# A hybrid mixer and mixture-of-experts layer: no scatters in the first expert pair, output weights loaded in quarters, the router's order and the token layout changed

### What is the reference?

```python
def reference(x, ...):
    xn = rmsnorm(x, norm1_scale)
    x = x + hybrid_mixer(xn, ...)      # attention (16 heads) and an RG-LRU, merged by gates, then @ w_out
    xn = rmsnorm(x, norm2_scale)
    x = x + moe_ffn(xn, ...)           # top 4 of 32 experts
    return rmsnorm(x, final_norm_scale)

def hybrid_mixer(...):
    ...
    merged = g_attn * (attn @ w_attn_proj) + g_rec * (rec @ w_rec_proj)
    return merged @ w_out

def moe_ffn(xn, router_w, router_b, w1, b1, w2, b2):
    logits = xt @ router_w + router_b
    top_vals, top_idx = lax.top_k(logits, 4)
    gates = softmax(top_vals)
    # for each expert e, over its tokens tok with gates g:
    h = x_pad[tok] @ w1[e] + b1[e]     # 1024 -> 2048
    y = clamped_swiglu(h) @ w2[e] + b2[e]
    acc = acc.at[tok].add(y * g)
```

### What was edited?

1. In the first pair (of the first round) the scatter matmuls, their add-back on VectorE and the three memsets of zeros are gone; semaphores are counted up in their stead.
2. The output weights come as four quarters of 1 MB. Each lies with its high part in one ring slot of its own, so that slots come free after each quarter. The projection runs quarters 0 and 1 over all four banks, then quarters 2 and 3 for banks 0 and 1, then for banks 2 and 3. Expert piece 6 waits for quarter 0, piece 7 for quarter 1, piece 8 for quarter 2, the rest for the end.
3. The first pair's `w2` pieces are fine too, and their slots come free one by one.
4. `norm2_scale` and `router_w` are loaded behind the attention instead of behind the recurrent projection. The product of the second token tile with `norm2_scale` moves from VectorE to POOL; TensorE's order of transposes, logits, bias and gather matmuls in the router changes, and VectorE's first `choose` comes ahead of the second mean square.
5. The normed tokens `xn2` and the activation `actS` are stored by VectorE and ScalarE with their columns in the order in which the gather and the transposes read them, so that TensorE reads contiguous columns; `actS` moves to another row of SBUF.
6. `load_long` and two-slot pieces are added to the code, but with `LONG_FROM = LONG_TO` no piece uses them.

```diff
+FREED = (10, 6, 8, 5, 7, 2, 0, 3, 1, 4, 9)
+LONG_FROM, LONG_TO = EP, EP
...
+        OUT_UNITS = (0, 3, 1, 4)
+        out_low = [place(f"out_low{q}", u * SLOT, [P, 2, D]) for q, u in enumerate(OUT_UNITS)]
+        out_high = [place(f"out_high{q}", u * SLOT + 2 * D, [P, 2, D]) for q, u in enumerate(OUT_UNITS)]
...
-        actS = row(6)[:, 1024:2048]
+        actS = row(3)[:, 1024:2048]
...
+        def chunk_of(k):
+            return slice(k * P, (k + 1) * P)
+
+        def piece_order(half_, stored):
+            if stored:
+                return half_.rearrange("p (i q) -> p q i", i=4)
+            return half_.rearrange("p (q i) -> p q i", i=4)
...
                 if j < W1_CHUNKS - 2:
...
+                elif first_round_pair and j < PAIR_CHUNKS - 1:
+                    sp_.wait_ge(w2_used, j - W1_CHUNKS + 1)
                 elif j < PAIR_CHUNKS - 2:
-                    sp_.wait_ge(w2_used, g + 1)
+                    sp_.wait_ge(w2_used, g + 3)
...
-            wait_mix_chunk_used(sp_, CH_O)
-            next_expert_load(8)
-            wait_mix_chunk_used(sp_, CH_O + 1)
-            next_expert_load(EP * PAIR_CHUNKS)
+            wait_mix_chunk_used(sp_, CH_AP + 1)
+            load_out(0)
+            next_expert_load(5)
+            wait_mix_chunk_used(sp_, CH_RP)
+            load_out(1)
+            load_out(2)
             wait_mix_chunk_used(sp_, CH_RP + 1)
+            load_out(3)
             next_expert_load(6)
+            for q, until in ((0, 7), (1, 8), (2, 9), (3, len(PIECES))):
+                if q < 3:
+                    sp_.wait_ge(out_used, q + 1)
+                else:
+                    b, before_ = use(U_O + 3)
+                    sp_.wait_ge(full[b], before_ + 1)
+                next_expert_load(until)
...
+            for h in range(2):                       # gpsimd
+                b, before_ = use(U_O + 2 + h)
+                pool.wait_ge(free[b], before_ + 1)
+                c = slice(h * NB, (h + 1) * NB)
+                pl.tensor_tensor(product[:, c], xs[:, 1, c], n2b[:, c], ALU.mult).then_inc(product_ready, 1)
...
+            for q in range(2):                       # tensor
                 for n in range(4):
...
+                    out_rows(q, n)
+            for n in range(2):
+                for q in (2, 3):
+                    out_rows(q, n)
+            out_rows(2, 2)
+            transposed2(0, 0)
+            out_rows(2, 3)
+            transposed2(0, 1)
+            out_rows(3, 2)
+            out_rows(3, 3)
...
             logits(0, 0)
             logits(0, 1)
+            transposed2(1, 0)
             transposed2(1, 1)
-            pe.wait_ge(bias_ready, 1)
-            pe.wait_ge(bias_rows_ready, 4)
-            first_biases((0, 1))
             logits(1, 0)
             pe.wait_ge(consts_ready, 6)
             pe.wait_ge(mask_ready, 1)
             mm(bank[7][:, 0:E], before[:], mask[:, 0, :], start=True, stop=True).then_inc(pos0_full, 1)
             logits(1, 1)
-            pe.wait_ge(pos0_read, 1)
-            mm(bank[7][:, E:2 * E], ones[:], mask[:, 0, :], start=True, stop=False)
+            pe.wait_ge(bias_ready, 1)
+            pe.wait_ge(bias_rows_ready, 4)
+            first_biases((0, 1))
...
-                    first_biases((2,))
-                    pe.wait_ge(first_sel, 1)
-                    gather_tokens(0)
+                    pe.wait_ge(first_sel, 1)
+                    gather_tokens(0, halves=(0,))
+                    first_biases((2,))
                     pe.wait_ge(mask_ready, 2)
+                    mm(bank[7][:, E:2 * E], ones[:], mask[:, 0, :], start=True, stop=False)
...
+                    gather_tokens(0, halves=(1,))
                     first_biases((3,))
                     pe.wait_ge(xn2_scaled, 2)
                     pe.wait_ge(sel_ready, 1)
...
-                        if k == 1:
-
-                            pe.wait_ge(scatter_empty, 3 * r + 3)
+                        if k == 1 and first_pair:
+                            pe.wait_ge(g_free[1], a1)
+                            pe.sem_inc(g_full[0], 2)
+                            pe.sem_inc(g_full[1], 2)
+                        if k == 1 and not first_pair:
...
                             scatter(0, (a0, a1), g * 2 + 1 + 1)
-                        if k == 2:
+                        if k == 2 and not first_pair:
                             scatter(1, (a0, a1), None)
...
                         for c in range(4):
                             last = tr(G[j][:, c * P:(c + 1) * P],
-                                      actS[:, act_rows(4 * j + c)], ident[:])
+                                      actS[:, chunk_of(4 * j + c)], ident[:])
...
+            act.wait_ge(attn_ready, PAIRS)
+            act.wait_ge(recL_ready, 4)
+            act.dma_start(n2b, norm2_scale[0].partition_broadcast(P)).then_inc(norms_in, 16)
+            act.dma_start(rw, router_w[0].rearrange("(k p) e -> p k e", p=P)).then_inc(rw_in, 16)
             act.dma_start(rb, router_b[0].partition_broadcast(P)).then_inc(rb_in, 16)
...
-            wait_mix_chunk_used(act, CH_RP + 1)
-            act.dma_start(n2b, norm2_scale[0].partition_broadcast(P)).then_inc(norms_in, 16)
-            act.dma_start(rw, router_w[0].rearrange("(k p) e -> p k e", p=P)).then_inc(rw_in, 16)
...
             for h in range(2):
-                fn(xn2[:, 1, h * NB:(h + 1) * NB], xn2[:, 1, h * NB:(h + 1) * NB], ACT.Copy,
+                c = slice(h * NB, (h + 1) * NB)
+                fn(piece_order(xn2[:, 1, c], True), piece_order(product[:, c], False), ACT.Copy,
                    scale=stat[:, 2 * TT + 1:2 * TT + 2]).then_inc(xn2_scaled, 1)
...
             x1(1, 1)
-            xn2_product(0)
+            choose(0)
             dve.wait_ge(square_by_scalar, 2)
             mean_square(1)
-            xn2_product(1)
-            choose(0)
...
-                v.memset(yH[:].bitcast(fp32), 0.0).then_inc(scatter_empty, 1)
-                v.memset(yL[:].bitcast(fp32), 0.0).then_inc(scatter_empty, 1)
-                v.memset(selT[:].bitcast(fp32), 0.0).then_inc(scatter_empty, 1)
+                if not isinstance(r, int):
+                    v.memset(yH[:].bitcast(fp32), 0.0).then_inc(scatter_empty, 1)
+                    v.memset(yL[:].bitcast(fp32), 0.0).then_inc(scatter_empty, 1)
+                    v.memset(selT[:].bitcast(fp32), 0.0).then_inc(scatter_empty, 1)
...
-                        v.scalar_tensor_tensor(actS[:, half(j)], lin[:, half(j)], 1.0, sig[:, half(j)],
+                        v.scalar_tensor_tensor(actS[:, half(j)].rearrange("p (i q) -> p q i", i=4),
+                                               lin[:, half(j)].rearrange("p (q i) -> p q i", i=4), 1.0,
+                                               sig[:, half(j)].rearrange("p (q i) -> p q i", i=4),
                                                ALU.add, ALU.mult).then_inc(act_ready, 1)
```

More of the change, by code:

```diff
@@ L82, with first_round_pieces @@
 SLOT_OF = [(5, 7, 2, 6, 0, 3, 1, 4)[n % SLOTS] for n in range(TWO)]
-FIRST_SLOT_OF = [(10, 6, 8, 5, 7, 2, 0, 3, 1, 4, 9)[n % DEPTH] for n in range(EP * PAIR_CHUNKS)]
+FREED = (10, 6, 8, 5, 7, 2, 0, 3, 1, 4, 9)
+LONG_FROM, LONG_TO = EP, EP
+def first_round_pieces():
+    pieces = []
+    for i in range(EP):
+        if LONG_FROM <= i < LONG_TO:
+            pieces += [(i, js) for js in ((0, 2), (1, 3), (4, 6), (5, 7), (8,), (9,), (10,), (11,))]
+        else:
+            pieces += [(i, (j,)) for j in range(PAIR_CHUNKS)]
+    held = {slot: (-1, n) for n, slot in enumerate(FREED)}
+    slot_of, signal_of, fills, held_by = {}, {}, {}, []
+    count = dict.fromkeys(FREED, 0)
+    for i, js in pieces:
+        choices = [(u,) for u in range(DEPTH)] if len(js) == 1 else [(u, u + 1) for u in range(DEPTH - 1) if u != R - 1]
+        slots = min(choices, key=lambda us: (max(held[u] for u in us), min(held[u] for u in us)))
+        held_by.append([held[u] for u in slots])
+        count[slots[0]] += 1
+        for u, j in zip(slots, js):
+            held[u] = (i, j)
+            slot_of[i, j], signal_of[i, j], fills[i, j] = u, slots[0], count[slots[0]]
+    return pieces, slot_of, signal_of, fills, held_by, count
+PIECES, FIRST_SLOT_OF, FIRST_SIGNAL_OF, FIRST_FILLS, HELD_BY, FIRST_COUNT = first_round_pieces()
 U_XNT, U_X, U_Q, U_K, U_V, U_Y, U_AP, U_RP, U_O, U_XNT2 = 0, 4, 8, 12, 16, 20, 32, 36, 40, 44
@@ L252, in build @@
         logits_full, pos_full = sem("logits_full"), sem("pos_full")
-        out_half = sem("out_half")
+        out_used = sem("out_used")
+        out_in = [sem(f"out{q}_in") for q in range(4)]
         hidden_full, y_full = sem("hidden_full"), sem("y_full")
@@ L425, in load_fine @@
                 if j < W1_CHUNKS:
-                    first = 2 * P * (j // 2)
-                    src = moe_w1[0, bass.ds(i * 2, 2), first:first + 2 * P, :].rearrange("e (p k) n -> p e k n", k=2)
+                    first = 4 * P * (j // 4)
```

(90 more changed lines are left out.)

92 lines of the change are left out of this document (42 added, 50 removed).

### What did one profiled run look like?

One profiled execution on the slowest core, in us unless ns is written; L12 is line 12 of the kernel. 1 busy time (PEld: TensorE's weight loads), 2 busy tenths in 40 slices (PEclk: granted clock), 3 DMA queues, 4 the chain that ended last, 5 costly groups with the idle time before them and its releaser, 6 DMA issues.

```text
span 1208.0 us, 14573 instructions
## 1 busy us (share of the span) xinstructions
PE 1130.1 (94%) x6038; PEld 602.7 (50%) x6038; DVE 392.3 (32%) x679; ACT 272.0 (23%) x459; POOL 77.7 (6%) x71
## 2 busy tenths in 40 slices
PE   8999999999999999998988989989898989798997
PEld 6998999996434344343434343434343434243432
DVE  5997765655221222111111111111111212121212
ACT  6566666333101021010101010101010202020102
POOL 2000014200000000000000000000000000000000
PEclk9999999999999999999999999999999999999999
DMA  8646355779999999999999999999999999999995
GB/s 265 210 140 251 112 196 212 288 266 387 427 419 426 426 426 427 428 426 429 426 429 426 426 427 428 425 426 428 426 428 427 428 427 426 427 428 426 428 421 204
DMA packets 55903, 449.86 MB, mean 372 GB/s; under 512 B 8192, under 2 KB 10336, under 8 KB 29984
## 3 DMA queue, kind: packets, MB, share of 16 engines
q1 hardware_dynamic: 54048, 447.69, 89.8%
q10 hardware_dynamic: 1792, 1.25, 0.4%
HBM read 447.87 MB, written 1.05 MB: 372 GB/s over the span
## 4 chain that ended last, share of the span: by engine, by line
issue 78%; PE 16%; POOL 3%; ACT 1%; DVE 1%; DMA 0%; ACTq 0%; POOLq 0%; DVEq 0%
PE bank L668 4%; PE bank L670 4%; PE bank L669 4%; POOL arena L651 2%; PE bank L1052 1%; PE bank L739 1%; PE bank L781 0%; PE bank L791 0%; DMA arena<-in_norm_scale 0%; PE bank L803 0%; POOL xnL L610 0%; PE bank L776 0%; ACTq L1115 0%; ACT high_w L1145 0%; POOL recL L633 0%
## 5 line engine op out<-in xcount | busy, mean ns | idle before, releaser
L993 PE MATMUL bank<-ring,arena 128*64 128x512 f32 x1184 | 354.5, 608 | 33.3 <-DMA ring<-in_moe_w 22.6
L993 PE MATMUL bank<-arena 128*64 128x512 f32 x864 | 282.1, 609 | 25.3 <-DMA arena<-in_moe_w 13.9
L993 PEld LDWEIGHTS bank<-ring,arena 128*64 128x64 f32 x1184 | 112.0, 140 | 194.9 <-issue 194.9
L993 PEld LDWEIGHTS bank<-arena 128*64 128x64 f32 x864 | 88.8, 140 | 147.8 <-issue 147.4
L1052 PE MATMUL bank<-arena 128*64 128x512 f32 x560 | 161.8, 597 | 0.0
L1052 PE MATMUL bank<-ring,arena 128*64 128x512 f32 x464 | 140.4, 597 | 0.0
L1361 ACT ACTIVATE arena<-arena 128x512 f32<-128x512 f32 x32 | 20.2, 630 | 523.7 <-DVE arena L1810 523.7
L1832 DVE SCALAR_TENSOR_TENSOR yL<-bank,slot_gate,yH 128x512 fp32r<-128x512 f32 x31 | 23.3, 750 | 288.6 <-ACT yH L1376 288.6
L668 PE MATMUL bank<-xnH,high_w 128*128 128x256 f32 x384 | 111.5, 290 | 0.6 <-DVE low_w L1462 0.4
L669 PE MATMUL bank<-xnL,high_w 128*128 128x256 f32 x384 | 108.6, 283 | 0.0
L670 PE MATMUL bank<-xnH,low_w 128*128 128x256 f32 x384 | 108.6, 283 | 0.0
(11 more groups left out here) (252 smaller groups left out, 1096.6 us busy)
## 6 DMA issues: line engine op xcount, KB each, us to landing
ring<-in_moe_w SPq DMA_DIRECT2D x103, 2048.0 KB, 40.6
arena<-in_moe_w SPq DMA_DIRECT2D x89, 2048.0 KB, 40.6
ring<-in_w_in SPq DMA_DIRECT2D x13, 2048.0 KB, 7.9
ring<-in_w_attn_proj SPq DMA_DIRECT2D x2, 2048.0 KB, 8.6
ring<-in_w_rec_proj SPq DMA_DIRECT2D x2, 2048.0 KB, 7.9
ring<-in_w_out SPq DMA_DIRECT2D x2, 2048.0 KB, 10.8
arena<-in_x SPq DMA_DIRECT2D x2, 512.0 KB, 4.5
ring<-in_w_in SPq DMA_DIRECT2D x2, 512.0 KB, 7.1
```

The source lines that it names most:

```text
L993: last = mm(H[b][s, :], xgT[:, k, s], w[e][:, b * NB:(b + 1) * NB], start=False, stop=(k == W1_CHUNKS - 1))
```

### What were the times without the change?

| what | value |
|---|---|
| median of 3 runs | 1208.83 us |
| profiled execution, its own time | 1209.76 us |
| its span in the trace | 1208.0 us |
| PE busy | 1130.1 us (94%) |
| DVE, ACT, POOL busy | 392.3, 272.0, 77.7 us |
| DMA moved | 449.86 MB, mean 372 GB/s |
| granted TensorE clock, mean | 0.986 |

### Faster or slower?

Change in run time: +0.17%.

The changed kernel takes 1212.12 us (median of 10, 1211.51 to 1212.84); the kernel before, timed beside it, 1209.49 us (1208.53 to 1211.48). The ratio is 1.0017 with a 95% interval of 1.0009 to 1.0025: 0.17% slower and clear of the noise, where 1207.0 us and a gain were forecast; it also lies above the forecast range of 1205.2 to 1209.0 us. The profiled execution took 1212.16 us with a span of 1210.4 us, 2.4 us more than the span before.

A forecast was written before the change was run, and what follows sets the result against it. The prediction took the DMA engines, full at 427 GB/s from about 340 us, as the bound. 2.0 us gained in the first pair less 0.2 us in the router made 1.8 us: 1207.0 us, range 1205.2 to 1209.0 us.

The forecast's parts named there:

- The end moves by as much as the queue's last hole moves; only the first pair matters.: Weight queue: DMA full at 427 GB/s from about 340 us, holes in the first pair; the end follows the last hole.
- No first scatters and single `w2` slots gain 2.0 us at a given start.: First pair: without scatters the queue stays full from 293.3 us; last late piece leaves by 332.6 us, 2.0 us gained.
- the end keeps its length: Stretch past the last weights: its length was forecast to stay unchanged.
- Loads that leave earlier in the projection buy nothing lasting by themselves.: Output projection: pieces 6 to 8 leave up to some 4 us earlier, nothing lasting; queue runs dry before the 12th piece.
- the sum for the first pair: First pair: eight pieces of 2.097 MB at 427 GB/s take 39.3 us from 293.3 us, ending by 332.6 us.
- The router decides the rest one for one; I take 0.2 us back.: Router before the experts: late second-tile transposes and half a gather behind the positions delay the start, 0.2 us lost.
- The way named to the other side: Router: reordering starts the experts 2.5 us later, or interleaved stores run at a fraction of speed; 1209.5 us, slower 0.10.

### Why was the prediction wrong?

The main cause of the measured outcome: the experts start 4.7 us later (294.43 instead of 289.73 us). In the new order of the output projection and the router, and with interleaved stores, VectorE and ScalarE deliver later; TensorE waits for them for 2.5 us instead of 1.2 us, and its granted clock is 0.50 (1.2 GHz) for 6.8 us just ahead of the experts, where the kernel before kept 1.00. The stream of expert weights, which needs the first expert step to go on, runs dry. The rest of the change gives 2.3 us back, and 2.4 us of loss remain in the span. Putting the order of before back alone took 2.4 us off (1209.69 us); filling TensorE's waits with matmuls of ones, and nothing else, took 2.8 us off (1209.34 us). With both, the kernel took 1208.06 us, 1.7 us less than the kernel before with such matmuls: with the router no longer late, close to the 1.8 us that were forecast for the whole change.

- **"The end moves by as much as the queue's last hole moves; only the first pair matters." Right.** From 340 us on the DMA engines move 426 to 427 GB/s in every kernel. Over seven kernels without the first scatters the start of the experts went from 289.5 to 296.0 us, and the end followed one for one: 915.6 to 916.3 us behind it each time.
- **"No first scatters and single `w2` slots gain 2.0 us at a given start." Right in size; that the gain is theirs alone is not shown.** Span less start fell from 918.3 and 918.0 us in the two kernels with the scatters to 916.0 us, though that hides two terms: up to the last pair's weights the changed kernel gains 2.9 us, and the last pair and the end behind it give 0.6 us back, 0.35 us of it because the interleaved store of `actS` takes 1.04 instead of 0.69 us there. That last term was missed: the forecast said that the end keeps its length. The working has a slip of 0.3 us too: it sets the end of a late issue (334.6 us) against the start of another (293.3 us), and by starts alone (334.3 us) it gives 1.7 us.
- **"Loads that leave earlier in the projection buy nothing lasting by themselves." Not tested, and the gain above needs them.** It is right that the earlier loads left a hole: pieces 6 and 8 (2 MB of expert weights each) left 5.0 and 3.1 us earlier, and the queue ran dry from 292 to 300 us (69 GB/s) in front of the 12th piece, which left 3.7 us after the start of the experts, as it had before. But the sum for the first pair starts from an empty queue at that point, and in the kernel before it was not empty: 430 GB/s from 292 to 300 us. What that kernel lacked behind it, 417 instead of 428 GB/s from 300 to 340 us, is 0.44 MB, by an estimate from these two windows 1.0 us of the stream. So the first pair alone can hardly have given the 2.0 us; no run put the scatters, the quarters or the single slots back one by one.
- **"The router decides the rest one for one; I take 0.2 us back." This is the step that failed: it is 4.7 us.** Four parts of it:
  - *The order of the projection was left out.* The forecast looked at the second tile's transposes and at the gather. But banks 2 and 3 now finish together, so the first `x1` (the residual sum) of the second tile comes at 277.65 instead of 274.89 us, and with it the two stores of the normed tokens that stand ahead of the last `x1`. VectorE's 1.94 us of idle time ahead of it are gone.
  - *The stores were taken at their old length.* Interleaved and beside POOL's product, the two take 3.05 instead of 1.42 us; interleaved alone 2.14 us, beside POOL alone 2.43 us. In the old order the longer stores hid in VectorE's idle time and cost nothing (start at 289.53 us with TensorE's waits filled, 289.14 us in the kernel before with its waits filled, whose projection ran 0.6 us earlier); in the new order they are on the path. With straight stores and the new order the start was 293.18 us: 3.4 us from the order, with the product on POOL in it, 1.3 us from the interleaving.
  - *The root was delayed by `choose`.* The forecast named a delay of ScalarE's squares and root, but by the transposes. In the trace the root waits 1.57 us for the mean square, which stands behind the first `choose` on VectorE, and TensorE's last logits wait 0.8 us for the copy behind the root. No run moved `choose` alone.
  - *The clock was left out.* With TensorE's waits filled the clock stayed at 1.00 and the start was at 291.55 us: 2.9 of the 4.7 us are the clock, 1.8 us the longer chain. These parts overlap the ones by order and stores and are not added to them. The Trainium skill's page "TensorE: Matmul & The Clock Gate" (part 1, on the HAM clock gate) says that the array runs at 1.2 GHz by default and that activity releases it to 2.4 GHz; the trace agrees, the granted clock is 0.50 after the waits and 1.00 with matmuls of ones in them.
- **The way named to the other side was the right mechanism in part** (a reordered router that starts the experts 2.5 us later, or slow interleaved stores, 1209.5 us), at about half its size and without the clock, and it had a chance of 0.10.

What stays open: how the new order's parts (bank order, late transposes, `choose` ahead of the mean square, product on POOL, half a gather behind the positions) share the 3.4 us, since they were put back together only. Also open is when these short waits bring the clock down. All five changed kernels without filled waits lost it in their profiles, the three with the new order for 6.8 us and the two with the order of before for 3.4 us, and the waits that lie ahead of the drop differ: 2.3 us in the changed kernel, 0.8 us in the two with the order of before, 1.1 us with straight stores read at every fourth column, and 0.6 us with straight stores and the layout of before. The kernel before kept full clock with a wait of 0.8 us at the same place. Each is one profiled execution, and filling the waits of the kernel before showed no gain that can be told (ratio 0.9999, 0.9990 to 1.0008). So it is shown that filling the waits keeps the clock up, and not that the longer waits of the new order are what brings it down.

### What carries over to other kernels?

Where a stream of weights waits for its first consumer, a later start of that consumer costs its full length: here the end followed it one for one in seven kernels. Loads issued earlier moved the hole in front of it and did not make up for the later start. Before reordering a chain across engines, follow the one value that ends it and look at the idle time in front of it: here 1.94 us of slack on VectorE were the room that the reordering used up, and an operation put ahead of the mean square kept ScalarE waiting for 1.57 us. A kernel that is limited by DMA can still lose by TensorE's clock where TensorE's work gates the queue; a few spare matmuls in its waits are a cheap test, and here a cure worth 2.8 us of the changed kernel's 1212.1 us, but nothing that can be told in the kernel before.

### What did the runs show of the hardware?

- No single wait of TensorE in the router was over 1.0 us, and the granted clock still fell to 0.50. In the changed kernel it fell at 285.0 us, inside the last of three waits of 1.0, 0.7 and 0.8 us that began at 281.1 us; with the order of before put back it fell at 284.6 us, after one wait of 0.8 us. Filled with ten bf16 matmuls of 128x512, the waits of the changed kernel left it at 1.00.
- In the token gather a float32 weight load of 128x128 takes 192 ns from contiguous columns, 196 ns from every second and 329 ns from every fourth; for the transposes of the activation it is 141 ns contiguous and 207 ns from every fourth. The Trainium skill's page "SBUF — State Buffer" (section "Door 1: The DMA port swizzle", the note on cachelines) says that a line has 16 bytes and that full bandwidth wants at least two hits in a line; the steps of 8 and 16 bytes here agree with that. The same note puts the step that is free at 4 float32 values; the 329 ns say otherwise, and the measurement decides.
- VectorE's three-operand operation on 128x512 float32 takes 0.69 us with a straight output and 1.04 us with the output interleaved at a step of 128 elements; ScalarE's scaled copies of the same kind took 2.10 us for two instead of 1.33 us.
- With POOL's product beside them VectorE's two straight stores took 2.43 instead of 1.42 us, and POOL's product 1.74 us instead of 1.27 us. The Trainium skill's page "SBUF — State Buffer" (section "SBUF: two separate sides") calls the port that the two share an exclusive lock, under which one of them blocks fully. The trace agrees: VectorE's first store, which started 0.14 us ahead of POOL's product, kept its length of 0.75 us, the product took 0.47 us longer, and the second store took 1.76 us and ended 0.55 us behind the product.
